# Low-rank weights as four slots of the weight stream, ScalarE copying half of the turned input, and RWKV's level products spread over four quarters of TensorE

### What does this kernel compute?

```python
dh = _shift(h) - h                       # h: (1, 256, 2048)
xw = h + dh * mu_wa[0]
xa = h + dh * mu_wa[1]
w = jnp.exp(-DECAY_SCALE * jax.nn.sigmoid(w0 + jnp.tanh(xw @ w1) @ w2))   # w1: (2048, 64)
a = jax.nn.sigmoid(a0 + (xa @ a1) @ a2)                                   # a1: (2048, 64)
...
def step(state, inp):
    rt, wt, kt, vt, kkt, at = inp
    sa = jnp.einsum('bhvk,bhk->bhv', state, -kkt)
    state = (state * wt[:, :, None, :] + sa[..., None] * (kkt * at)[:, :, None, :]
             + vt[..., :, None] * kt[..., None, :])
    return state, jnp.einsum('bhvk,bhk->bhv', state, rt)
```

### What does the change do?

The low-rank weights become a section "lora" of one block, four slots long, behind "qkv" in the stream. Each of its units holds w1 and a1 twice; VectorE scales one copy by the mixing factors and subtracts it from the other, in the ring. The pass over the gain falls away, since the split input carries it. The stream's own code multiplies, evacuates and scales the block, and one addition shifts and sums the halves. In the start, ScalarE makes every second copy of the turned input. In RWKV the matrix and its transpose are swapped to opposite halves of the partitions and to different banks of PSUM, so that products that used two quarters of the TensorE array (rows and columns both low or both high) now also use the two crossed quarters; the first level's matrix is transposed and copied by TensorE (n0) in both forms, and one VectorE addition is made in place of two.

```diff
+        def lora_cols(b, r):
+
+            return [(piece(I[w][0], r * UNIT * P, 0, 64), 64 * n, 64) for n, w in enumerate(("w1", "a1", "w1", "a1"))]
+
...
         section("qkv", 12, 16, columns(w1, 4096))
+        section("lora", 1, 16, lora_cols)
         section("za", 4, 16, columns(w1, 7168))
         section("rkv", 12, 16, columns(w1, 0))
...
+        def wait_copied(eng, g):
+
+            if g % 2:
+                eng.wait_ge(copied_too, g // 2 + 1)
+            else:
+                eng.wait_ge(copied, g // 2 + 2)
+
...
                 if g >= 3:
-                    pe.wait_ge(copied, g - 1)
+                    wait_copied(pe, g - 3)
                 for c in range(2):
...
             for g in range(8):
-                act.wait_ge(copied, g + 2)
+                if g % 2 == 0:
+                    act.wait_ge(turned, g + 3)
+                    act.activation(xt[:, 2 * g + 2:2 * g + 4, :], sp_[:, (g + 1) % 3, :].rearrange("p (c t) -> p c t", c=2),
+                                   ACT.Copy).then_inc(copied_too, 1)
+                wait_copied(act, g)
                 for c in range(2 * g, 2 * g + 2):
...
             for g in range(9):
-                if g < 8:
+                if g < 8 and g % 2 == 0:
                     v.wait_ge(turned, g + 2)
                     v.tensor_copy(xt[:, 2 * g:2 * g + 2, :],
...
-        lm = area(low, 7424, DC, P)
-        lw = area(high, 12288, DC, P)
-        hidden, before = high[:, 14336:14592], high[:, 14592:14849]
+        low_rank = area(high, 12288, 2)
+        hidden = low_rank[:, 0, :]
         a2s = high[:, 14912:15936]
...
-            sp.dma_start(lw[:, :, 0:64], I["w1"][0].rearrange("(c p) n -> p c n", p=P)).then_inc(lora_loaded, 16)
-            sp.dma_start(lw[:, :, 64:128], I["a1"][0].rearrange("(c p) n -> p c n", p=P)).then_inc(lora_loaded, 16)
...
+        def mix_vector(v):
+
+            mu = par("mu_wa", 0, 32).rearrange("p (m c o) -> p c m o", m=2, o=1)
+            for r in range(2):
+                yield 2 * r
...
+                own = ring[:, u % RING, :, 0:128]
+                shifted = ring[:, u % RING, :, 128:256]
+                v.wait_ge(unit_loaded[u % RING], loads_of_unit[u])
+                v.tensor_tensor(shifted.rearrange("p c (m n) -> p c m n", m=2), shifted.rearrange("p c (m n) -> p c m n", m=2),
+                                mu[:, 8 * r:8 * r + 8].to_broadcast([P, 8, 2, 64]), ALU.mult).then_inc(lora_mixed, 1)
+                v.wait_ge(lora_mixed, 2 * r + 1)
+                v.tensor_tensor(own, own, shifted, ALU.subtract).then_inc(lora_mixed, 1)
...
-            yield 8
-            v.wait_ge(lora_loaded, 80)
-            half_of = lambda a, m: a[:, :, 64 * m:64 * m + 64]
-            column = lambda name, c0: par(name, c0, 16).rearrange("p (c o) -> p c o", o=1).to_broadcast([P, DC, 64])
-            for m in range(2):
-                yield 8 + m
-                v.tensor_tensor(half_of(lw, m), half_of(lw, m), column("pre", 0), ALU.mult).then_inc(lora_mixed, 1)
-            for m in range(2):
-                yield 10 + m
-                v.wait_ge(lora_mixed, 1 + m)
-                v.tensor_tensor(half_of(lm, m), half_of(lw, m), column("mu_wa", 16 * m), ALU.mult).then_inc(lora_mixed, 1)
...
-                yield 12 + m
-                v.wait_ge(lora_mixed, 3 + m)
-                v.tensor_tensor(half_of(lw, m), half_of(lw, m), half_of(lm, m), ALU.subtract).then_inc(lora_mixed, 1)
-            yield 35
-            v.wait_ge(lora_hidden, 1)
...
-            v.tensor_tensor(hidden, sp_[:, 2, 0:TOK], rstd[:, :], ALU.mult).then_inc(lora_shifted, 1)
-            v.tensor_tensor(before[:, 1:TOK + 1], sp_[:, 3, 0:TOK], rstd[:, :], ALU.mult).then_inc(lora_shifted, 1)
-            v.wait_ge(lora_shifted, 2)
-            v.tensor_tensor(hidden, hidden, before[:, 0:TOK], ALU.add).then_inc(lora_shifted, 1)
+            yield 0
+            wait_scaled(v, "lora", 0)
+            v.tensor_tensor(hidden[:, 1:], hidden[:, 1:], low_rank[:, 1, 0:TOK - 1], ALU.add).then_inc(lora_shifted, 1)
...
         def lora_tensor(pe):
-            yield 17
-            pe.wait_ge(lora_mixed, 6)
-            pe.wait_ge(copied, 10)
-            for c in range(DC):
-                yield 17 + c
-                pe.matmul(sp_[:, 2, 0:TOK], lw[:, c, :], xt[:, c, :], start=(c == 0), stop=(c == DC - 1), skip_group_check=True)
-                mm = pe.matmul(sp_[:, 3, 0:TOK], lm[:, c, :], xt[:, c, :], start=(c == 0), stop=(c == DC - 1), skip_group_check=True)
-            mm.then_inc(lora_hidden, 1)
-            yield 37
-            pe.wait_ge(lora_shifted, 3)
+            yield 1
+            pe.wait_ge(lora_shifted, 1)
+            pe.wait_ge(lora_loaded, 48)
             for g in range(4):
-                yield 37 + 2 * g
...
-            DV = ["sigmoid", "kka", "r_hat", "z_hat", "b_hat", "k_hat", "ab", "al0", "xt0", "ak", "x0"] + [f"xx{l}" for l in range(1, 6)]
...
+                self.pair = sp_[:, 2 * th:2 * th + 2, :].rearrange("p b t -> p (b t)")[:, 256:768].rearrange("p (u c s) -> p u c s", u=2, c=4)
...
-                    dv.wait(v, "al0", i)
-                    dv.did(v.tensor_tensor(self.xx[:, 1], self.al[:, 0], eye4, ALU.add), "xt0")
...
-                    dv.did(v.tensor_tensor(self.xx[:, 0], c4(y[:, 0:256]), eye4, ALU.add), "x0")
+                    dv.did(v.tensor_tensor(self.xx, self.pair, eye2.rearrange("p (o q t) -> p o q t", o=1, q=1).to_broadcast([P, 2, 4, 64]), ALU.add), "x0")
...
                         if l < 5:
-                            dv.did(v.tensor_tensor(self.xx, y.rearrange("p (u c s) -> p u c s", u=2, c=4), self.xx, ALU.add), f"xx{l}")
+                            dv.did(v.tensor_tensor(self.xx, self.pair, self.xx, ALU.add), f"xx{l}")
                         else:
-                            dv.did(v.tensor_tensor(self.xx[:, 1], c4(y[:, 256:512]), self.xx[:, 1], ALU.add), "xx5")
+                            dv.did(v.tensor_tensor(self.xx[:, 0], c4(x[:, 256:512]), self.xx[:, 0], ALU.add), "xx5")
...
+                    ac.wait(pe, "bonus", i)
                     for c in range(4):
-                        for s in HS:
-                            m = mm(y[s, c * 64:(c + 1) * 64], self.al[s, 0, c, :], eye2[s, :])
+                        for s, o in ACROSS:
+                            mm(y[s, c * 64:(c + 1) * 64], self.al[s, 0, c, :], eye2[s, :])
+                        for s, o in ACROSS:
+                            m = mm(x[o, 256 + c * 64:256 + (c + 1) * 64], eye2[s, :], self.al[s, 0, c, :])
                     pe_.did(m, "n0")
...
-                            for s in HS:
-                                m = mm(x[s, c * 64:(c + 1) * 64], self.al[s, l % 2, c, :], self.xx[s, 0, c, :])
+                            for s, o in ACROSS:
+                                m = mm(x[o, c * 64:(c + 1) * 64], self.al[s, l % 2, c, :], self.xx[s, 1, c, :])
                         pe_.did(m, f"y{l}")
                         yield t + 2
                         ac.wait(pe, f"y{l}", i)
                         for c in range(4):
-                            for s in HS:
-                                if l < 5:
-                                    mm(y[s, c * 64:(c + 1) * 64], self.xx[s, 1, c, :], self.yb[s, c, :])
-                                m = mm(y[s, 256 + c * 64:256 + (c + 1) * 64], self.yb[s, c, :], self.xx[s, 1, c, :])
+                            if l < 5:
+                                for s, o in ACROSS:
+                                    mm(y[s, c * 64:(c + 1) * 64], self.xx[o, 0, c, :], self.yb[o, c, :])
+                            for s, o in ACROSS:
+                                m = mm(x[o, 256 + c * 64:256 + (c + 1) * 64], self.yb[o, c, :], self.xx[o, 0, c, :])
                         pe_.did(m, f"xx{l}")
...
-                        for s in HS:
+                        for s, o in ACROSS:
                             if c:
-                                mm(x[s, 0:64], self.zrb[s, c, 0, :], self.states[(c - 1) % 2][s, :], True, False)
-                            m = mm(x[s, 0:64], self.ak[s, c, 0:64], self.tok[s, 0, c, :], c == 0, True)
+                                mm(x[o, 0:64], self.zrb[s, c, 0, :], self.states[(c - 1) % 2][s, :], True, False)
+                            m = mm(x[o, 0:64], self.ak[s, c, 0:64], self.tok[s, 0, c, :], c == 0, True)
...
-                            m = mm(y[s, 0:64], self.xx[s, 1, c, :], self.w0b[s, :])
+                        for s, o in ACROSS:
+                            m = mm(y[s, 0:64], self.xx[o, 0, c, :], self.w0b[o, :])
...
-        threads.append(Thread("lora", 0, 0.5, sync=lora_sync, gpsimd=lora_pool, vector=lora_vector, tensor=lora_tensor, scalar=lora_scalar))
+        threads.append(Thread("lora_ones", 3, 1.0, gpsimd=lora_pool))
+        threads.append(Thread("lora_mix", S["lora"].slot0 - 3.5, 1.0, sync=lora_sync, vector=mix_vector))
```

(84 more changed lines are left out.)

### What does the profiler show before the change?

One profiled execution on the slowest core, in us unless ns is written; L12 is line 12 of the kernel. 1 busy time (PEld: TensorE's weight loads), 2 busy tenths in 40 slices (PEclk: granted clock), 3 DMA queues, 4 the chain that ended last, 5 costly groups with the idle time before them and its releaser, 6 DMA issues.

```text
span 3546.0 us, 52729 instructions
## 1 busy us (share of the span) xinstructions
PE 3433.4 (97%) x22178; PEld 2975.6 (84%) x22178; DVE 2214.0 (62%) x3064; ACT 1553.9 (44%) x2142; POOL 282.9 (8%) x313
## 2 busy tenths in 40 slices
PE   8999999998989999999999999999999899999998
PEld 7888878777878888788888888888888788888887
DVE  5567655556667567677666446655778766456644
ACT  4445333333452445444544334444454444334443
POOL 3100121220010110111100000001000000000000
PEclk9999999999999999999999999999999999999999
DMA  6554433335644655545556665565555566655654
GB/s 190 184 168 155 132 108 110 98 104 168 198 127 134 194 166 161 183 150 172 188 181 190 190 190 185 188 191 184 166 164 157 155 190 190 190 178 186 196 187 133
DMA packets 587491, 592.45 MB, mean 167 GB/s; under 512 B 20901, under 2 KB 581365, under 8 KB 587126
## 3 DMA queue, kind: packets, MB, share of 16 engines
q1 hardware_dynamic: 587254, 589.08, 52.8%
HBM read 582.72 MB, written 6.32 MB: 166 GB/s over the span
## 4 chain that ended last, share of the span: by engine, by line
PE 89%; DVE 6%; ACT 2%; issue 2%; DMA 1%; SPq 0%; POOL 0%; ACTq 0%; DVEq 0%; POOLq 0%
PE gp L2380 53%; PE gp L2386 28%; PE sidep L1067 4%; DVE w_parts L2309 2%; ACT w_parts L2302 1%; PE sidep L525 1%; DMA high<-bias_rows 0%; DVE stage L2022 0%; ACT lo_half L1935 0%; DVE stage L2026 0%; PE sidep L1303 0%; DMA ring<-w_branch_rwkv 0%; PE sidep L1381 0%; SPq L2136 0%; PE sidep L1640 0%
## 5 line engine op out<-in xcount | busy, mean ns | idle before, releaser
L2309 DVE TENSOR_TENSOR w_parts<-ring,w_parts 128x1024 fp32r<-128x1024 f32 x1084 | 1366.8, 1283 | 435.7 <-ACT w_parts L2302 434.2
L2380 PE MATMUL gp<-x_parts,w_parts 128*128 128x512 f32 x5856 | 1520.6, 400 | 18.4 <-issue 10.6
L2302 ACT ACTIVATE w_parts<-ring 128x1024 fp32r<-128x1024 f32 x1084 | 1108.9, 1052 | 424.0 <-PE gp L2386 416.9
L2380 PEld LDWEIGHTS gp<-x_parts,w_parts 128*128 128x128 f32 x5856 | 1059.6, 191 | 217.1 <-issue 17.7
L2386 PEld LDWEIGHTS gp<-x_parts,w_parts 128*128 128x128 f32 x5856 | 799.6, 192 | 59.4 <-issue 3.0
L2386 PE MATMUL gp<-x_parts,w_parts 128*128 128x256 f32 x5856 | 831.7, 285 | 0.2 <-DVE w_parts L2309 0.2
L2380 PE MATMUL gp<-ff_parts,w_parts 128*128 128x512 f32 x2816 | 715.9, 396 | 4.4 <-ACT w_parts L2302 4.4
L2380 PEld LDWEIGHTS gp<-ff_parts,w_parts 128*128 128x128 f32 x2816 | 505.0, 188 | 101.4 <-ACT w_parts L2302 5.2
L1935 ACT ACTIVATE lo_half<-gp 128x512 f32<-128x512 f32 x255 | 152.2, 597 | 982.9 <-PE gp L2386 982.9
L2022 DVE TENSOR_TENSOR stage<-gp,lo_half 128x512 f32<-128x512 f32 x184 | 127.1, 691 | 470.3 <-ACT lo_half L1935 470.3
L2386 PEld LDWEIGHTS gp<-ff_parts,w_parts 128*128 128x128 f32 x2816 | 385.3, 188 | 32.0
(11 more groups left out here) (372 smaller groups left out, 1689.4 us busy)
## 6 DMA issues: line engine op xcount, KB each, us to landing
ring<-w_in SPq DMA_DIRECT2D x220, 1024.0 KB, 5.3
ring<-w_ff SPq DMA_DIRECT2D x128, 1024.0 KB, 5.9
ring<-w_up SPq DMA_DIRECT2D x64, 1024.0 KB, 6.2
ring<-w_down SPq DMA_DIRECT2D x64, 1024.0 KB, 5.5
ring<-w_out SPq DMA_DIRECT2D x48, 1024.0 KB, 5.5
ring<-w_branch_attn SPq DMA_DIRECT2D x8, 1024.0 KB, 5.5
ring<-w_branch_rwkv SPq DMA_DIRECT2D x8, 1024.0 KB, 5.8
gate_scratch<-stage SPq DMA_DIRECT2D x16, 256.0 KB, 2.4
```

Source lines behind the costliest of these rows:

```text
L2302: act.activation(w_parts[:, q % PARTS, 0], ring[:, u % RING, SLOT * (q % 2):SLOT * (q % 2) + SLOT, :], ACT.Copy).then_inc(high_split, 1)
L2309: v.tensor_tensor(w_parts[:, q % PARTS, 1], ring[:, u % RING, SLOT * (q % 2):SLOT * (q % 2) + SLOT, :], w_parts[:, q % PARTS, 0].bitcast(F ...
L2380: pe.matmul(gp[:, k % 2, j, :, :], w_parts[:, q % PARTS, 0, c, j * P:(j + 1) * P], operand(s, b, SLOT * n + c), start=(n == 0 and c == 0), ...
```

### How fast was the old version?

| what | before |
|---|---|
| measured time, median of 3 | 3547.86 us |
| time of the profiled execution | 3547.73 us |
| span of the profiled execution | 3546.0 us |
| PE busy | 3433.4 us (97%) |
| DVE busy | 2214.0 us (62%) |
| ACT busy | 1553.9 us (44%) |
| mean granted TensorE clock | 0.987 |
| chain that ended last, share of PE | 89% |
| DMA moved | 592.45 MB |

### What did the forecast say?

TensorE was taken to bound the kernel, busy 97% of the span. Terms 2.6 + 2 + 1.5 + 9 - 2 gave 13 us less, 3534.8 us; the prediction was 3534.5 us, range 3521 to 3546 us.

### Did it help?

Change in run time: -0.45%.

The changed kernel takes 3535.66 us (median of 5 runs, 3529.28 to 3537.35) against 3547.86 us before (3545.77 to 3552.17 in the runs beside it). That is 12.2 us less by the medians. The ratio of the runs is 0.9955, with a 95% interval of 0.9943 to 0.9967. It is not the quotient of the two medians: by it the kernel is 16 us faster, and its interval reaches from 12 to 20 us. The profiled execution after has a span of 3534.8 us, 11.2 us less; it took 3536.55 us, one of the two longest of the five, and had the lowest mean granted clock of them (0.984 against 0.985 to 0.987).

The account below looks back on a forecast made before the run.

Parts of the forecast that it names:

- low-rank: Low-rank part: 32 fp32 matmuls, 13.8 us in all, replaced by four slots of 11.2 us in all; 2.6 us gained.
- VectorE's passes: Chain between 39 and 47 us: six VectorE passes of about 1.13 us become four where VectorE has room; 2 us gained.
- copies: Start: VectorE loses four copies of 0.60 us before the split input, ScalarE makes them; 1.5 of 2.4 us gained.
- levels: RWKV's first four levels: 32 matmuls in 2.06 us, 16 times, fall towards 1.03 us on four quarters; 9 us gained.
- n0: RWKV: doubled n0 costs 0 to 4 us, its earlier wait for ScalarE perhaps 1 us; 2 us lost for both.
- The upper bound of 16 us: RWKV levels: saving if quarters that share rows run side by side; cut to 9 us as weight loads may eat part.

### Why the prediction came out near, and which of its steps failed

The forecast was 3534.5 us, from terms that add up to 13.1 us less, and the kernel takes 3535.66 us. The step that carries the gain, matmuls on four quarters that run beside each other, was right in kind; that the number came out within 1.2 us is luck. Three terms of the gain were too high, by 3.9 us together (low-rank 1.4, VectorE's passes 2.0, copies 0.5), and two were too low, by 8.2 us (levels 6.2, n0 2.0). That would have made 17.4 us, and the profile has 11.2: the other 6.2 us went to what the forecast left out, mostly the granted clock.

**What made the kernel faster.** Almost all of it is the spread of RWKV's level products over four quarters of TensorE. A group of 32 matmuls of 64x64 by 64 columns fell from 2.06 to 1.09 us, and there are sixteen such groups. With that part alone the kernel took 3534.08 us against 3551.41 us (ratio 0.9958, interval 0.9944 to 0.9972), no less of a gain than the whole change (0.9955, interval 0.9943 to 0.9967).

**Levels, forecast 9 us, measured 15.2 to 15.5.** The upper bound of 16 us was the right number, and it was discounted for weight loads that might not overlap. They did: four records on the four quarters begin within 20 ns and the next four 60 ns after the first, though each record's weight load is 135 ns long in the trace, so quarters that share their rows run beside each other as well as those that do not. The evidence that the forecast used, the overlap of two column halves (eight records of 128 columns in 0.66 us), was read too cautiously. In that group the records begin in pairs, 7 ns apart within a pair and 0.11 us from one to the next of the last three pairs, which is the time of one record of 128 columns: the two halves overlapped in full, weight loads included. It was also right to credit the crossing: with the two products in two banks and in the new order, but on two quarters, the groups still took 2.01 us and the kernel's time did not change by anything that can be told (ratio 0.9993, interval 0.9983 to 1.0002). The Trainium skill, in "TensorEngine Tiling (Array Packing)", Key Properties, says that tiles operate independently and that different tiles can execute weight loads and matmuls in parallel; 2.06 to 1.09 us for the same 64 records agrees.

**The doubled transpose n0 and its earlier wait, forecast 2 us lost, measured nothing.** 32 records took 1.08 us before and 64 take 1.09 us after: the second half went into the idle quarters. The earlier wait for ScalarE does not show in the stage, since with the RWKV part alone 15.2 of the 15.5 us that the sixteen groups give arrived between the first gates slot and the first branch slot.

**Low-rank matmuls against slots, forecast 2.6 us gained, measured 14.5 less 11.2 us, of which 2.1 us went back, so 1.2.** The terms were right: slots 8 to 16 lost 14.5 us of fp32 matmuls and what surrounds them, and the four new slots cost 11.2 us, 2.79 us each, so that their weights, fetched in pieces of 64 columns, did not arrive late. What the forecast did not see is where the projections land. They moved from beside qkv to beside za, where ScalarE's silu alternates with their sigmoid. Each change between the two is a table load of 1.28 us, and TensorE waits in order for the sigmoids of the round before. Here is the chain of the changed kernel at the two slots that took 4.62 and 5.62 us, where a round alone makes a slot 4.05 us:

```profile
181.24 0.83 ACT low L683 x2
182.07 0.95 ACT w_parts L2313
183.05 1.23 DVE w_parts L2320
...
184.94 0.62 issue
185.56 1.28 ACT L683
186.85 0.85 ACT low L683 x2
187.74 1.13 PE sidep L669 x4
```

and TensorE's two waits there, from its timeline:

```profile
182.12 1.13 PE L669 MATMUL sidep<-high 64*128 64x256 f32 x4 [0.48 <-ACT low L683]
187.74 1.13 PE L669 MATMUL sidep<-high 64*128 64x256 f32 x4 [1.49 <-ACT low L683]
```

The order to read is the last four lines of the chain: the sigmoids' table cannot be loaded until the silu ahead is done ("issue" covers the silu of 0.63 us at 184.91), and L669 on TensorE waits 1.49 us for the sigmoids. The wait of 0.48 us has no table load in it: there the sigmoids stood on ScalarE behind the evacuation of za's first block (L1942, at 180.74). Setting the four rounds between two silus cut the stretch from za to rkv from 51.9 to 50.5 us and TensorE's waits in it from 2.0 to 0.6 us. The Trainium skill, in "ScalarE: Activation LUTs", What ACT_TABLE_LOAD costs, gives about 1283 ns for the load itself; the trace's 1.28 us agrees. Nothing more than the load was spent on that switch: it began 0.02 us after the silu had ended, and the sigmoid began 0.01 us after it. With the low-rank part alone no difference could be told (ratio 0.9993, interval 0.9984 to 1.0002).

**The six VectorE passes, forecast 2 us gained, measured nothing beyond 0.4.** This step failed by reading the chain as a price list. The passes do stand in the chain that ended last, between 39 and 47 us, but TensorE did not pause there. Its timeline in the kernel before has the slots 2.79 to 2.80 us apart, as where nothing runs beside them:

```profile
36.54 2.00 PE L2380 MATMUL gp<-x_parts,w_parts 128*128 128x512 f32 x8
...
39.34 2.00 PE L2380 MATMUL gp<-x_parts,w_parts 128*128 128x512 f32 x8
...
42.13 2.00 PE L2380 MATMUL gp<-x_parts,w_parts 128*128 128x512 f32 x8
...
44.92 2.00 PE L2380 MATMUL gp<-x_parts,w_parts 128*128 128x512 f32 x8
...
47.30 0.70 PE L657 MATMUL sidep<-low,high 128*128 128x256 f32 x2 [0.38 <-DVE high L642]
```

The chain went through VectorE because of one wait of 0.38 us, that of the first low-rank matmul for the last pass, and from there back along VectorE's program. That wait is the most that the passes cost, and it is counted in the 14.5 us above. VectorE's passes ran beside full slots of TensorE and delayed none of them. With the low-rank part alone slot 8 began at 44.96 us, before at 44.92.

**ScalarE's copies, forecast 1.5 us, measured 1.0.** Slot 8 begins 0.98 us sooner with the whole change, and no sooner with the low-rank part alone. In the three profiles with these copies it begins at 43.94 to 44.00 us, in the other four at 44.84 to 46.33. The 46.33 is that of the RWKV part alone, where nothing of the start is changed and slot 4 began 1.4 us later than before, so the start scatters by more than this gain.

**The granted clock, not in the forecast.** It stood at 1.2 GHz for 30 us between the first gates and the first branch slot after, and for 19 us before; the stretch cost 4.0 us more than with the RWKV part alone, whose work there is the same and which had 19 us. Over the whole span it was 113 us after and 96 us before. Here is the largest such fall that the changed kernel has and the kernel with the RWKV part alone has not, first in the changed kernel and then the same point of the program, 3.5 us later, in the other:

```profile
723.40:730.20 6.80, 5.25 (x50) 5.25 (x52) 5.93 (x13) 0.97 (x3) 0.96 (x1) 0.50 0.28 93
```

```profile
726.90:733.70 6.80, 5.26 (x71) 4.81 (x72) 6.73 (x15) 0.96 (x3) 1.14 (x2) 1.00 0.30 92
```

These are rows of the busy time by stretch: its length, then busy time and count of records of TensorE, its weight loads, VectorE, ScalarE and GpSimd; the last three columns are granted clock, DMA share and GB/s. In 6.8 us TensorE was busy for 5.25 us with 50 records at half clock, and for 5.26 us with 71 records at full clock. A further 3.4 us at 1.2 GHz that the kernel before had beside rkv was absent after (1.5 us gained), and two others, beside v2 and in3, came new (2.5 and 1.5 us lost). All three profiled kernels with the whole change or a variant of it had 30 us of low clock in the RWKV stage, the others about 19. What brings it is not settled: with eight more matmuls ahead of the stage, which then began 7.5 us later (3.5 us by them, the rest by two further falls of the clock), the falls in it moved but not their sum, and neither the RWKV part alone nor the low-rank part alone had more than 19 us. The copies were not tried with only one of the other parts. Nor is the loss the same in every execution: the profiled one had the lowest mean clock of the five (0.984), and those at 0.986 and 0.987 that took 3529.28 and 3530.63 us were 6 to 7 us shorter. So of the 14.9 us that stood at the branch section, 11.2 were left at the end, and most of the difference stands in these stretches.

Laid end to end by the profiles: 1.0 (copies) + 1.2 (low-rank) + 1.5 (clock beside rkv) + 15.2 (levels) - 4.0 (clock in RWKV) = 14.9 us at branch, less 3.7 us behind it, mostly clock, gives 11.2 us.

### What carries over to other kernels?

Small products that use only the diagonal quarters of TensorE leave half of it free. Storing one operand pair on the opposite half of the partitions, so that its products cross, nearly halved their time here (2.06 to 1.09 us), and further 64x64 work put into the idle quarters was free (1.08 to 1.09 us). Before an engine's pass is priced because it stands in the chain that ended last, look at whether the bounding engine's own starts are spaced wider there than elsewhere. When a side job moves along the stream, look at which functions ScalarE uses at the new place: here a table load of 1.28 us stood in a wait of 1.49 us.

### What did the hardware show that was not expected?

- Four quarters of 64x64 in fp32 took 1.09 us for 64 records, 17 ns a record, against 32 ns on two quarters. Weight loads of 64x64 between all of them (135 ns each) did not limit it. On two quarters, separate banks for the two products were worth 0.05 of 2.06 us.
- The granted clock fell in stretches of about 3.4 and 6.8 us while TensorE was busy most of the time, and a kernel with the same RWKV work had 19 or 30 us of it. That is 4 us, a third of the 12.2 us between the medians, and it has to be kept apart before a small change is judged by one profile.
